# The scan of one head overlapped with the preparation of the next, in a two-block transformer kernel

**Trace summary.** The page is one execution under the profiler, slowest core; times in us unless marked ns, Lnnn a source line. Parts: engine busy times, 40 slices in busy tenths (PEclk is TensorE's granted clock), DMA queues, the critical chain, the costliest instruction groups (busy, mean ns, idle before and its releaser), DMA issues.

```text
span 4472.4 us, 56799 instructions
## 1 busy us (share of the span) xinstructions
PE 3981.6 (89%) x23036; PEld 3388.1 (76%) x23036; DVE 1699.1 (38%) x3643; ACT 1472.0 (33%) x2339; POOL 1371.2 (31%) x466
## 2 busy tenths in 40 slices
PE   6798999999889998999889899999988778769998
PEld 6677877887767787878789787888877677657777
DVE  3835242322482515232342464111135565653111
ACT  2334333232233424233223462211214444432221
POOL 1212323333312132333322211222223454623333
PEclk7899999999879999999989999999999989869999
DMA  2121324333213141443311201222221111102232
GB/s 89 57 81 55 111 69 124 110 118 109 70 38 97 40 130 52 138 122 106 103 65 58 58 16 38 57 62 66 57 75 38 38 38 29 48 7 79 81 89 76
DMA packets 480270, 323.53 MB, mean 72 GB/s; under 512 B 31545, under 2 KB 476300, under 8 KB 480012
## 3 DMA queue, kind: packets, MB, share of 16 engines
q1 hardware_dynamic: 430092, 269.57, 20.9%
q10 hardware_dynamic: 49920, 50.33, 3.4%
HBM read 316.13 MB, written 2.16 MB: 71 GB/s over the span
## 4 chain that ended last, share of the span: by engine, by line
PE 66%; DVE 9%; POOL 7%; ACT 5%; issue 2%; SPq 1%; DMA 1%; ACTq 0%; DVEq 0%; POOLq 0%
PE psum L265 19%; PE psum L267 18%; PE psum L266 18%; POOL w_lo L87 4%; PE psum L768 2%; ACT w_hi L223 2%; PE psum L745 2%; PE psum L756 1%; SPq L2273 1%; POOL hg_factors L2945 1%; PE psum L1046 1%; POOL hg_factors L2946 1%; PE psum L2719 1%; DVE hg_factors L2853 1%; DVE a_work L1586 1%
## 5 line engine op out<-in xcount | busy, mean ns | idle before, releaser
L87 POOL TENSOR_TENSOR w_lo<-w_raw,w_hi 128x2048 fp32r<-128x2048 f32 (+3 forms) x278 | 1131.5, 4071 | 2748.3 <-ACT w_hi L223 2748.3
L223 ACT ACTIVATE w_hi<-w_raw 128x2048 fp32r<-128x2048 f32 (+3 forms) x278 | 472.3, 1699 | 1154.6 <-PE psum L267 1128.2
L265 PE MATMUL psum<-xF_hi,w_hi 128*128 128x512 f32 x1232 | 500.7, 406 | 61.9 <-POOL w_lo L87 19.8
L267 PE MATMUL psum<-xF_hi,w_lo 128*128 128x512 f32 x1232 | 491.9, 399 | 0.0
L266 PE MATMUL psum<-xF_lo,w_hi 128*128 128x512 f32 x1232 | 489.8, 398 | 0.0
L265 PE MATMUL psum<-ffn_h_hi,w_hi 128*128 128x512 f32 (+1 forms) x1056 | 380.0, 360 | 28.2 <-POOL w_lo L87 19.5
L267 PE MATMUL psum<-ffn_h_hi,w_lo 128*128 128x512 f32 (+1 forms) x1056 | 377.6, 358 | 0.0
L266 PE MATMUL psum<-ffn_h_lo,w_hi 128*128 128x512 f32 (+1 forms) x1056 | 377.6, 358 | 0.0
L265 PEld LDWEIGHTS psum<-xF_hi,w_hi 128*128 128x128 f32 x1232 | 237.3, 193 | 120.5 <-issue 50.1
L267 PEld LDWEIGHTS psum<-xF_hi,w_lo 128*128 128x128 f32 x1232 | 236.6, 192 | 53.9
L266 PEld LDWEIGHTS psum<-xF_lo,w_hi 128*128 128x128 f32 x1232 | 237.2, 193 | 50.4
(11 more groups left out here) (540 smaller groups left out, 8422.2 us busy)
## 6 DMA issues: line engine op xcount, KB each, us to landing
w_raw<-in_w_in_dram SPq DMA_DIRECT2D x54, 1024.0 KB, 5.3
ada_w<-in_ada_w_dram ACTq DMA_DIRECT2D x48, 1024.0 KB, 5.0
w_raw<-in_ffn_w_in_dram SPq DMA_DIRECT2D x88, 512.0 KB, 5.0
w_raw<-in_w_in_dram SPq DMA_DIRECT2D x82, 512.0 KB, 4.2
w_raw<-in_ffn_w_out_dram SPq DMA_DIRECT2D x32, 704.0 KB, 4.5
w_raw<-in_w_branch_dram SPq DMA_DIRECT2D x80, 256.0 KB, 4.5
w_raw<-in_hg_w_in_dram SPq DMA_DIRECT2D x32, 512.0 KB, 5.1
w_raw<-in_na_w_qkv_dram SPq DMA_DIRECT2D x12, 1024.0 KB, 5.1
```

What stands on the lines that cost most here:

```text
L87: return eng.tensor_tensor(pair.lo, src, pair.hi.bitcast(F32), ALU.subtract)
L223: act.activation(self.w(j).hi, self.raw_w(j), ACT.Copy).then_inc(*self.high_done.up(1))
L265: pe.matmul(out, left.hi, right.hi, start=first, stop=False)
L267: return pe.matmul(out, left.lo, right.hi, start=False, stop=last)
```

**Timings so far.**

| what | value |
| --- | --- |
| time, median of 3 runs | 4470.32 us (4463.84 to 4472.79) |
| the profiled execution | 4474.22 us, its span 4472.4 us |
| PE (TensorE matmul) busy | 3981.6 us, 89% |
| DVE (VectorE) busy | 1699.1 us, 38% |
| ACT (ScalarE) busy | 1472.0 us, 33% |
| POOL (GpSimd) busy | 1371.2 us, 31% |
| granted TensorE clock, mean | 0.935 of full speed |
| stretch of the scan, 3430 to 3990 us: PE busy in each 70 us | 54.40, 57.68, 51.89, 56.26, 53.98, 54.99, 50.03, 32.85 us |

**Reference program.**

```python
def forget_gate(f_pre, lb):
    f32 = f_pre.astype(jnp.float32)
    log_f = jnp.logaddexp(jnp.log(lb), jnp.log1p(-lb) + jax.nn.log_sigmoid(f32))
    k = (1.0 - lb) * jax.nn.sigmoid(-f32)
    return k.astype(f_pre.dtype), log_f

def chunked_gated_scan(q, k, v, log_f, s0):
    ...
    def step(S, xs):
        qc, kc, vc, gc = xs
        b = jnp.cumsum(gc, axis=2)
        decay = jnp.exp(jnp.where(lower, b[:, :, :, None, :] - b[:, :, None, :, :], -jnp.inf))
        a = jnp.einsum('bhtk,bhtsk,bhsk->bhts', qc, decay, kc)
        o = jnp.einsum('bhts,bhsv->bhtv', a, vc) + jnp.einsum('bhtk,bhkv->bhtv', qc * jnp.exp(b), S)
        b_end = b[:, :, -1]
        S_new = (jnp.exp(b_end)[..., None] * S
                 + jnp.einsum('bhsk,bhsv->bhkv', kc * jnp.exp(b_end[:, :, None] - b), vc))
        return S_new, o
    ...

def hgrn2_mixer(h_lat, h_ctx, w_in, lb, norm_g, w_o, need_ctx_out):
    # q, v, g, f_fwd, f_bwd = split(h @ w_in); q = silu(q); k, log_f = forget_gate(f, lb), both ways
    # o = scan forwards + scan backwards, over context, then latents
    # out = (rms_norm(o, norm_g) * silu(g)) @ w_o
    ...
```

**Modification.** The preparation of head h+1 (sigmoids, logarithm, lower bounds, sums) is issued in the stage of head h, around level seven. To make that possible the forget inputs are projected first, `f` and `k` get two buffers, and the sigmoids that make q and g into silu are taken later, all together, into a factor buffer; the evictions of q and g become plain copies. Three parts of the projections stand before the levels and one after each of levels zero to six; the output product stands before the rest. The values keep one buffer, and all six of their units stand behind the output product of the odd heads (1, 3, 5). GpSimd writes the low part of a waiting weight block in quarters behind levels one to four, and the others behind level seven; the gate's product stands behind level four. In the neighborhood attention, the first 32 bias transfers are issued by ScalarE's queue in four lots of eight during the products, where they stood in SyncE's queue behind the weights.

```diff
--- before.py
+++ after.py
@@ -177,10 +177,10 @@
         s = self.turn[j] % self.SPLIT
         return Pair(*(x[:, s, 0:nk * n].rearrange("p (k n) -> p k n", k=nk) for x in (self.ring.hi, self.ring.lo)))
 
-    def load(self, sp, hold):
-
-
-        while self.issued < min(self.taken + self.RAW + self.SPLIT - hold, len(self.jobs)):
+    def load(self, sp):
+
+
+        while self.issued < min(self.taken + self.RAW + self.SPLIT, len(self.jobs)):
             j = self.issued
             if self.jobs[j][3] and j >= self.taken + self.RAW:
                 break
@@ -204,6 +204,18 @@
             pool.wait_ge(*self.high_done.at(self.turn[j] + 1))
             low_part(pool, self.w(j), self.raw_w(j)).then_inc(*self.low_done.up(1))
 
+    def low_quarter(self, pool, j, quarter):
+
+        nk = self.jobs[j][0]
+        ks = slice(nk * quarter // 4, nk * (quarter + 1) // 4)
+        if quarter == 0:
+            pool.wait_ge(*self.high_done.at(self.turn[j] + 1))
+        if ks.start == ks.stop:
+            return
+        last = low_part(pool, self.w(j)[:, ks, :], self.raw_w(j)[:, ks, :])
+        if quarter == 3:
+            last.then_inc(*self.low_done.up(1))
+
     def high_parts(self, act, upto=None):
 
 
...
@@ -232,15 +244,15 @@
         else:
             pe.wait_ge(*self.low_done.at(self.turn[j] + 1))
 
-    def start_weights(self, sp, hold=0):
-
-
-
-        self.load(sp, hold)
-        to = min(self.issued, self.taken + self.SPLIT - hold)
-        self.plan = [j for j in self.whole[self.split_n:] if j < to]
-        self.split_n += len(self.plan)
-        self.high_n = self.low_n = 0
+    def start_weights(self, sp):
+
+
+
+        self.load(sp)
+        to = min(self.issued, self.taken + self.SPLIT)
+        new = [j for j in self.whole[self.split_n:] if j < to]
+        self.plan += new
+        self.split_n += len(new)
 
     def weights(self, block):
 
@@ -2164,9 +2176,9 @@
         return (KD, 2 * P, [(cols(w["hg_w_in_2"], 0, D + 2 * P * p, 2 * P), 0, 0)], False)
     jobs += [head(0, 0, 2), values(0), head(0, 3, 4)]
     for h in range(1, HGH):
-        jobs += [head(h, 0, 2), head(h, 3, 4)]
-        if h % 2 and h + 1 < HGH:
-            jobs.append(values(h // 2 + 1))
+        jobs += [head(h, 3, 4), head(h, 0, 2)]
+        if h % 2 == 0:
+            jobs.append(values(h // 2))
     return jobs + in_pieces(of("hg_w_o_2", 0), 0, D) + ffn_jobs(1)
 
 
@@ -2221,6 +2233,8 @@
         if n == acts[1][2]:
             act.wait_ge(*summed.at(12))
             act.activation(ms[:, :, :], ms[:, :, :], ACT.Sqrt, bias=C.eps6, scale=1.0 / 64).then_inc(*rooted.up(1))
+        if n in acts[1][3:7]:
+            load_first(act, acts[1].index(n) - 3)
 
     def factor(eng, t):
         x, m = tiles[t]
@@ -2244,8 +2258,7 @@
             for t in range(2):
                 factor(dve, 2 * dves[1].index(n) - 8 + t)
 
-    products(C, units, norms=[norm], wave=6, nb=6, act_after=act_after, dve_after=dve_after, also_ends=[(scaled, 12)],
-             sp_after=lambda sp: load_first(sp, summed))
+    products(C, units, norms=[norm], wave=6, nb=6, act_after=act_after, dve_after=dve_after, also_ends=[(scaled, 12)])
 
 
 def neighborhood(C, w, ada, small, hF, padded):
...
-            sp.wait_ge(*summed.at(12))
-            for dma in load(sp, 0):
+                        yield eng.dma_start(TR[64 * a + 8 * b:64 * a + 8 * b + 8, e, :, :], src)
+
+        def load_first(act, part):
+            for dma in load(act, 0, part):
                 dma.then_inc(*first_loaded.up(16))
 
         with ExitStack() as tmp:
@@ -2476,10 +2490,10 @@
                 return tmp.enter_context(nc.sbuf_tensor(f"hg_{n}", shape, F32))
             b = dict(
                 q=st("q", [P, 2, SEQ]),
-                V=st("v", [P, 2, 6, 2 * P]),
+                V=st("v", [P, 6, 2 * P]),
                 x=st("x", [P, 2, 2, 768]),
-                f=st("f", [P, 2, 768]),
-                k=st("k", [P, 2, 768]),
+                f=st("f", [P, 2, 2, 768]),
+                kd=st("kd", [P, 2, 768]),
                 kdT=st("kdT", [P, 5, P]),
...
@@ -2609,51 +2623,47 @@
 
 
     scan, project = h >= 0, h + 1 < HGH
-    x, f, k, kdT, qd, X, AT, S, S0, edge, oH, hN = (
-        b[n] for n in ("x", "f", "k", "kdT", "qd", "X", "AT", "S", "S0", "edge", "oH", "hN"))
-    q, V = b["q"][:, h % 2, :], b["V"][:, h // 2 % 2, :, P * (h % 2):P * (h % 2) + P]
-    x, next_x = x[:, h % 2, :, :], x[:, (h + 1) % 2, :, :]
+    kd, kdT, qd, X, AT, S, S0, edge, oH, hN = (
+        b[n] for n in ("kd", "kdT", "qd", "X", "AT", "S", "S0", "edge", "oH", "hN"))
+    kd = kd[:, :, :]
+    q, V = b["q"][:, h % 2, :], b["V"][:, :, P * (h % 2):P * (h % 2) + P]
+    f, k = b["f"][:, h % 2, :, :], b["x"][:, h % 2, :, :]
+    next_f, next_k = b["f"][:, (h + 1) % 2, :, :], b["x"][:, (h + 1) % 2, :, :]
     next_q = b["q"][:, (h + 1) % 2, :]
-    next_V = b["V"][:, (h + 2) // 2 % 2, :, :]
-    next_gate = b["gate"][:, min(h + 1, HGH - 1), :]
+    gate, next_gate = b["gate"][:, max(h, 0), :], b["gate"][:, min(h + 1, HGH - 1), :]
     kk = oH[:, h % 2, :]
     masks = b["masks"]
     squares = kdT[:, 0:4, :].rearrange("p c t -> p (c t)")
     ORDER = ((4, 5, 0, 1, 2), (5, 4, 3, 2, 1))
     INTO = ((0, 1, 2, 3), (3, 2, 1, 0))
     base = C.mm_n
-    odd, ends_pair = h % 2 == 1, h % 2 == 0 and h + 2 < HGH
+    odd = h % 2 == 1
     units = []
     if project:
-        own = [("q", 0), ("g", 0), ("f", 0), ("f", 1)]
-        if h < 0:
-            units = own[0:2] + [("v", m) for m in range(6)] + own[2:4]
-        elif odd:
-            units = [("v", m) for m in range(3, 6)] + own
+        values_too = [("v", m) for m in range(6)] if odd else []
+        if scan:
+            units = [("f", 0), ("f", 1), ("q", 0), ("g", 0)] + values_too
+            jf, jq = C.take(2)
+            jv = C.take() if odd else None
         else:
-            units = own + ([("v", m) for m in range(3)] if ends_pair else [])
-        if h < 0:
+            units = [("q", 0), ("g", 0)] + values_too + [("f", 0), ("f", 1)]
             jq, jv, jf = C.take(3)
-        else:
-            jq, jf = C.take(2)
-            jv = b["held"] if odd else C.take() if ends_pair else None
         weight = dict(q=jq, g=jq, f=jf, v=jv)
         for n, (kind, _) in enumerate(units):
             C.release[weight[kind]] = base + n + 1
-        if ends_pair:
-            C.release[jv] = base + len(units) + 3
-            b["held"] = jv
         C.mm_n += len(units)
     by_act = [n for n, (kind, m) in enumerate(units) if kind != "v" or m % 3 != 1]
-    by_dve = [n for n, (kind, m) in enumerate(units) if kind in "qg" or kind == "v" and m % 3 == 1]
+    by_dve = [n for n, (kind, m) in enumerate(units) if kind == "v" and m % 3 == 1]
+    unit = {u: n for n, u in enumerate(units)}
     evicted = b["evicted"]
+    silus = [(q_at, a) for q_at, a, wanted in ((next_q, 0, project), (gate, 1, scan)) if wanted]
 
     with C.stage("sig_done", "f_ready", "logged", "args", "arg_exps", "factors", "level_done", "picked",
                  "summed", "kd_args", "decays", "kd_done", "qd_done", "turned", "copied", "states_in", "state_done", "out_done",
-                 "taken", "act_took", "dve_took", "chain", "pool_chain", "squared", "counted") as (
+                 "taken", "act_took", "dve_took", "chain", "pool_chain", "squared", "counted", "silu_sigs", "silus_done", "gains") as (
             block, sig_done, f_ready, logged, args, arg_exps, factors, level_done, picked,
             summed, kd_args, decays, kd_done, qd_done, turned, copied, states_in, state_done, out_done,
-            taken, act_took, dve_took, chain, pool_chain, squared, counted):
+            taken, act_took, dve_took, chain, pool_chain, squared, counted, silu_sigs, silus_done, gains):
 
         pool_steps = []
         place = lambda n: C.pair(2 + n % 2)
...
@@ -2745,22 +2755,7 @@
                         if k == KD - 1:
                             last.then_inc(*C.mm.up(1))
                 del parts[0:4]
-            if scan:
-                for sem, value in evicted:
-                    pe.wait_ge(*sem.at(value))
-                fill(6)
-                C.enter(pe)
-                for n in range(LEVELS + 1):
-                    level(n)
-                    if n == 0 and h > 0:
-                        count()
-                    fill(1)
-                    if n in (1, 4):
-                        turn(n // 4)
-                    if n in (3, 6):
-                        state(n // 6)
-            fill(len(parts))
-            if scan:
+            def out():
                 pe.wait_ge(*picked.at(LEVELS + 1))
                 pe.wait_ge(*state_done.at(2))
                 for c in range(4):
@@ -2770,22 +2765,41 @@
                     last = pe.matmul(room[:, s], S[:, 1, c, :], qd[:, 1, s], start=False, stop=True)
                 last.then_inc(*out_done.up(1))
 
+            if scan:
+                for sem, value in evicted:
+                    pe.wait_ge(*sem.at(value))
```

(208 more changed lines are left out.)

**Outcome.** The kernel now needs 1.5% less time.

| | before | changed |
| --- | --- | --- |
| time, median (lowest to highest) | 4468.14 us (4463.84 to 4472.79) | 4402.64 us (4394.40 to 4411.91) |
| ratio to before, 95% interval | | 0.9854 (0.9831 to 0.9876) |
| span of the profiled execution | 4472.4 us | 4410.1 us |
| stretch from head 0's copy to head 7's | 494.4 us | 457.9 us |

The profiled executions differ by 62.3 us.

A forecast was written before the change was run, and what follows sets the result against it. With the preparation moved, TensorE's three leading parts were taken as the next bound. The scan's 13 us less, perhaps 3 from head 0 and 8 from the biases made -24 us: 4446 us, range 4408 to 4482.

The forecast's parts named there:

- about 3.4: Boundary between heads: with the preparation moved beside level seven, about 3.4 us of it stays behind the output, where 11.8 stood.
- the price of the values: Behind the output of heads 1, 3 and 5: six units of 24 matmuls, 144 x 0.21 = 30 us, exposed.
- Three leading parts of 10 us to level zero, picked 2 us later: Start of a head: TensorE's 48 matmuls at 0.21 us bound the way to level zero, picked about 2 us later.
- levels of 45 us, a head without values of 57: Level zero's pick to the copy estimated at 45 us, 46.6 before; a head without values then about 57 us.
- 49 was said: Last head of the scan, copy to copy: 49 us in the sum after the change, 58.7 us before.
- Head 0 gains perhaps 3: First head of the scan, outside the stretch from head 0's copy to head 7's: perhaps 3 us gained.
- The biases, 8 us: SyncE's queue: the first 32 bias transfers, ahead of the values' moves, held it 9.8 us; 8 counted as gain.
- The way to the other side: Scan: levels keep 46.6 us or more, VectorE stalled, 61 us a head, values 31, biases nothing: about 4484 us; slower 0.17.
- 484 was said: Head 0's copy to head 7's after the change: 6 x 57 + 49 + 3 x 31 = 484 us, 13 less.
- 497 us: Head 0's copy to head 7's before the change, put at 497 us from 74.8 for head 2 and 58.7 for the last.

**Why the prediction missed the size.**

The prediction said 24 us faster and the kernel became 65.5 us faster (4468.14 to 4402.64, ratio 0.9854, interval 0.9831 to 0.9876). The direction held, and so did the mechanism of the gain. Two terms of the sum were off, in opposite directions: the values were priced twice too high, 48 us too much, and the heads without them 22 us too low, so that the second error hid part of the first. In what follows, "the copy" is ScalarE's copy of a head's output, a level's "pick" is VectorE's COPY_PREDICATED, and a boundary is the time from one head's copy to the first pick of the next.

**The main cause, measured.** The gain comes from taking the serial preparation of the next head (sigmoids, logarithm, bounds, sums) out of the boundary between heads. With only that preparation put back behind the output's copy, and everything else of the change left in, the kernel took 4467.71 us, a ratio to the kernel before of 1.0004 (0.9993 to 1.0015): the whole gain was gone. From head 0's copy to head 7's that put 54.8 us back, 53.7 of them at the boundaries; the change had gained 36.5 there, because the values at three boundaries take part of it. From copy to the next exponents a boundary without values takes 3.3 us and not 11.8, as predicted (about 3.4).

**The failed step: the price of the values.** The prediction said that six units of values behind the output of heads 1, 3 and 5 cost 144 matmuls at 0.21 us, 30 us, each time. They cost 75.0 - 60 = 15 us each (heads behind values took 74.5 to 75.0 us from copy to copy, heads 1, 3 and 5 59.0 to 61.2), 45 us in all for the 93 that were counted. The 0.21 us had been read from a row at 3643.98 us in the kernel before, and that row lay in a stretch of half clock: the granted clock from 3642 to 3645 us was 0.51, and TensorE had just waited 3.07 us. The timeline of the kernel before shows these matmuls at 0.21 us from start to start, and 3 us further on at 0.12,

```profile
3642.07 0.42 PE L266 MATMUL psum<-w_lo,hg_h_hi 128*128 128x256 f32 x1
3642.28 0.42 PE L267 MATMUL psum<-w_hi,hg_h_lo 128*128 128x256 f32 x1
...
3645.71 0.28 PE L266 MATMUL psum<-w_lo,hg_h_hi 128*128 128x256 f32 x1
3645.83 0.29 PE L267 MATMUL psum<-w_hi,hg_h_lo 128*128 128x256 f32 x1
```

and that of the changed kernel, inside the block of values, at 0.12:

```profile
3523.78 0.28 PE L278 MATMUL psum<-w_lo,hg_h_hi 128*128 128x256 f32 x1
3523.90 0.28 PE L279 MATMUL psum<-w_hi,hg_h_lo 128*128 128x256 f32 x1
```
```profile
3522.80:3540.30 17.50, 17.03 (x145) 16.82 (x143) 6.97 (x17) 2.13 (x5) 1.83 (x2) 1.00 0.22 61
```

In the window (the columns are its length, PE, PEld, DVE, ACT and POOL busy, granted clock, DMA share and GB/s) TensorE is busy 17.03 of 17.50 us, at a granted clock of 1.00, which is the level of 2.4 GHz: 144 x 0.119 = 17.1 us. The Trainium skill, "TensorE: Matmul & The Clock Gate", section "Wait — 56ns, not 53.3ns?", gives start to start as columns / 1.2 GHz at the lower level and columns / 2.4 GHz + 2.5 ns at the upper. For 256 columns that is 213 and 109 ns; the traces agree at the lower (0.213) and show 0.119 at the upper, where each matmul here has a weight load of its own. With half of these matmuls left out the kernel was 24.0 us faster (4378.67 us). Each of the three boundaries was 5.9 us shorter, where half a block is 8.6 us at 0.119 and 15.3 at 0.213, which excludes the price at half clock; the 5.9 is less than 8.6 because TensorE then waited 2.44 us for a copy of values that VectorE makes behind the sums. Another 7.2 us came from the levels, at a higher clock whose reason is open.

**Three leading parts of 10 us to level zero, picked 2 us later.** The prediction took TensorE's projections ahead of level zero, 48 matmuls at 0.21 us, for the next bound. The first pick came 11.8 to 12.5 us behind the copy, which is the number that was said, but by luck, since the same matmul time at half clock stood in it and the bound is another. The parts take less: 24 matmuls of 512 columns at 0.234 us and 24 of 256 at 0.119 are 8.5 us, and TensorE then waited 2.05 us for GpSimd's factors in head 3. So it is the chain of exponents, Exp and factors behind the 3.3 us that sets the time, and not the parts.

**The second step that failed: levels of 45 us, a head without values of 57.** The heads took 59.0 to 61.2 us, their levels 46.8 to 48.7, and the last head 53.7 where 49 was said. The prediction counted the quartered low parts as a saving, and named as a cost that the query's weights are complete only with level four's quarter, but gave that cost no price of its own. With the low part whole behind level one the kernel took 4380.63 us, 22.0 us less than the changed one, and the levels of heads 1 to 6 43.1 to 45.2 us, close to what was said; with the four quarters in pairs behind levels one and two, 4388.60 us. TensorE waited 24.8 us for low parts over heads 1 to 7, and 7.8 before the change. With the low part whole that wait was gone, other waits grew, and TensorE's idle time fell by 8.1 us; its busy time for the same matmuls fell by 14.7 us, as the granted clock of the stretch rose from 0.87 to 0.93. So the late quarter cost more by the clock than by idle time. The last head's 4.7 us are not the quarters': with the low part whole it took 54.5 us. GpSimd writes a low part among its levels (5.0 us whole, 6.0 in quarters), where the kernel before wrote none; what that costs was not run apart. With the quarters gone the levels sum to 305.5 us, where the kernel before had 328.8. Fewer function tables (20 loads where there were 42, of 1.28 us each), low parts behind level seven and evictions without a silu product can each have a share in that; they were not run apart.

**Head 0 gains perhaps 3.** It gained 12.7 us, counted from the scan's first projection to its copy: 7.8 of them from the first product of its levels on. GpSimd writes no low part among its levels after the change, where it wrote two of 4.6 us before; that these made the difference was not tested. The other 4.9 us, ahead of its first level, have no cause that a run shows.

**The biases, 8 us.** Right: in front of the neighborhood attention, the first 32 bias transfers had kept back the transfers that move the values (na_v), and TensorE's wait for the moves fell from 16.65 to 6.97 us. With them on SyncE's queue again the wait was 16.73 us, and the scan began 9.2 us later, counted from the attention's first projection (one execution). The change gained 9.7 us at the attention's start; 7.5 of them are left where the scan begins.

**The way to the other side.** The prediction's case for a slower kernel, VectorE stalled by low parts beside its sums, did not come: the sums took 3.90 us in the changed kernel, as before. Stretched were the small products ahead of them, 1.77 us where 0.69 is alone, and that only in front of values, where TensorE's block covers it.

The sum over heads 1 to 7 with the measured figures: 3 x 59.9 for heads 1, 3 and 5, 3 x 74.8 for those behind values, and 53.7 is 457.8 us (457.9 in the trace); 484 was said, of which 48 too much were values and 22 too little heads. For the kernel before, the prediction put 497 us on this stretch, and it took 494.4.

**What to carry to other kernels.**

Before a matmul's duration from a trace is multiplied by a count, look at the granted clock of the stretch that it comes from, and ask at which clock the moved work will run: here the block moved right behind the output product ran at the full clock, and the same matmul cost 0.12 and not 0.21 us. The serial preparation of the next head paid in full when it moved beside the last level, where the levels grew no longer by it (327.1 us with it, 328.2 with it behind the copy). Work that fills TensorE at a boundary covers part of the boundary's own chain: with the preparation behind the copy, the 17.1 us of values made a boundary 10 us longer (32.0 and 22.0 us); with the shorter chain they made it 15 us longer (27.3 and 11.8 to 12.5). Spreading a helper's long instruction into pieces is only good up to the moment at which its last piece is wanted: find the consumer first, and put the last piece ahead of it.

**What the runs showed of the hardware.**

- A wait of TensorE cost more than its length. Behind 4.64 us of idleness the next matmuls of 512 columns stood 0.43 us apart, at a granted clock of 0.50 (3633.2 to 3638.5 us), where 0.234 is their distance at the full clock, so that 12 matmuls lost another 2.3 us. Over head 3 the granted clock was 0.86 with the late quarter and 0.97 without it, for the same matmuls.
- VectorE's difference of two SBUF tensors, 0.69 us alone, took 3.48 us beside a GpSimd low part of 5.04 us, and 1.7 us beside products of GpSimd. The Trainium skill, "SBUF — State Buffer", section "Who interferes with whom", says that a VectorE instruction with two SBUF inputs contends with a GpSimd instruction that reads SBUF, over a shared port pair that it calls an exclusive lock. The 3.48 us agree: the difference began at 3598.01 and ended at 3601.49, 0.54 us behind the low part's end at 3600.95.
- Eight transfers at a time on ScalarE's queue, 0.328 us each, did not delay the products that it evicts: from their first matmul to their last the attention's projections took 208.8 us before and 208.7 after the change, so the changed kernel kept the 3.2 us that it had been ahead.
